# Mixture of experts in a two-block network: the first expert block's gather, its slabs' order and the routing steps rearranged

## The diff under test

The first pair takes the slabs in the later pairs' order (four gate slabs of the largest group, four of the smallest, then the up slabs). Its gather is put in four pieces between the gate slabs, and ScalarE and VectorE alternate between two gathered columns and one slab split. The three counts (before, total of the first half, total) come from three products over shifted columns of a padded one-hot tile instead of five. The routing steps between the counts and `pmat` are fewer, and the order of the two middle groups is worked out later. SyncE waits for, and reads, each group's number only ahead of the first load that needs it. The exponential of the group logits goes ahead of the gather, and the second part of the gather goes ahead of the smallest group's first slab, with the hidden values of the pair made and turned later.

```diff
-            return up_at(t) + (UP_SLABS * (c // 4) + 4 * b + c % 4 if t else UP_SLABS * b + c)
+            return up_at(t) + UP_SLABS * (c // 4) + 4 * b + c % 4
...
-            sp.wait_ge(S["rt_order"], 1)
-            groups = [sp.value_load(order[0:1, p:p + 1], min_val=0, max_val=N_GROUPS - 1) for p in range(N_GROUPS)]
+            groups = {}
+            def group_at(p, ready):
+                sp.wait_ge(S["rt_order"], ready)
+                groups[p] = sp.value_load(order[0:1, p:p + 1], min_val=0, max_val=N_GROUPS - 1)
...
+            group_at(0, 1)
+            for t_ in range(PAIRS):
+                if t_ == IN_GROUP:
+                    group_at(1, 3)
+                    group_at(2, 3)
                 for half in range(2):
                     for b in range(2):
+                        if t_ == half == 0 and b:
+                            group_at(3, 2)
                         for c in range(4 * half, 4 * half + 4):
                             up_load(t_, c, b)
...                       # ScalarE
-            for i in range(2):
+            for i in range(4):
+                gather_hi(2 * i, True)
+                gather_hi(2 * i + 1, True)
                 moe_split_hi(i)
...
-                if t_ == 0 and m == 9:
+                if t_ == 0 and m == 10:
+                    for k in range(KD):
+                        gather_hi(k, False)
                     silu(0, (0, 1), up_index(0, 3, 0) + 1)
                 if t_ == 0 and m == 12:
-                    for k in range(KD):
-                        gather_hi(k, False)
-                if t_ == 1 and m == 1:
                     silu(0, (SMALL,), up_index(0, 3, 1) + 1)
...                       # VectorE, routing: 26 steps from the counts to slot before, 19 after
-            v.tensor_scalar(tn("cneg", 4), total, -1.0, None, ALU.mult)
-            link(v.reduce_max(tn("cmax", 1), total, AX_X))
-            link(v.reduce_max(tn("cmin", 1), tn("cneg", 4), AX_X))
...
+            link(v.scalar_tensor_tensor(out=key, in0=bank(0, 4, 8), scalar=8.0, in1=const("first"), op0=ALU.mult, op1=ALU.add))
+            v.reduce_max(kmax, key, AX_X)
+            link(v.tensor_scalar(far, key, -1.0, None, ALU.mult))
...
+            v.tensor_copy(order[:, 0:1], most).then_inc(S["rt_order"], 1)
...
             place_tokens(0, SLOTS_FIRST)
-            place_tokens(SLOTS_FIRST, SLOTS)
+            v.tensor_copy(order[:, 3:4], fewest).then_inc(S["rt_order"], 1)
...
-            for i in range(2):
+            for i in range(4):
+                gather_lo(2 * i, True)
+                gather_lo(2 * i + 1, True)
                 moe_split_lo(i)
+                if i == 1:
+                    place_tokens(SLOTS_FIRST, SLOTS)
...
+                if t_ == 1 and m == 4:
+                    hidden(0, (1, 0), up_index(0, 7, 0) + 1)
...                       # TensorE
-            pe.matmul(bank(0, 4, 8), const("ones"), group[0], start=True, stop=False)
-            pe.matmul(bank(0, 4, 8), const("ones"), group[1], start=False, stop=True)
-            pe.matmul(bank(0, 4, 0), before, group[0], start=True, stop=True)
-            pe.matmul(bank(0, 4, 4), const("ones"), group[0], start=True, stop=False)
-            pe.matmul(bank(0, 4, 4), before, group[1], start=False, stop=True).then_inc(S["rt_counts"], 1)
+            pe.matmul(bank(0, 12), before, group[:, 4:16], start=True, stop=False)
+            pe.matmul(bank(0, 12), ones, group[:, 0:12], start=False, stop=False)
+            pe.matmul(bank(0, 4, 8), ones, group[:, 4:8], start=False, stop=True).then_inc(S["rt_counts"], 1)
...
+            for k in range(4):
+                gather(k, True)
+            for c in range(4):
+                pe.wait_ge(S["g_lo"], 2 * c + 2)
+                up(0, c, 0)
+                if c < 2:
+                    gather(2 * c + 4, True)
+                    gather(2 * c + 5, True)
+                if c == 2:
+                    turn_places()
+            slot_weight_sums()
             pe.wait_ge(S["sm_done"], 1)
-            pe.wait_ge(S["g_lo"], KD)
-            for c in range(UP_SLABS):
-                up(0, c, 0)
-                if c == 3:
-                    slot_weight_sums()
-                if c == 5:
-                    pe.wait_ge(S["ws_ready"], 1)
-                    for k in range(KD):
-                        gather(k, False)
-            for c in range(UP_SLABS):
-                if c < 4:
-                    pe.wait_ge(S["g_lo"], KD + 2 * c + 2)
+            for k in range(KD):
+                gather(k, False)
+            pe.wait_ge(S["ws_ready"], 1)
+            for c in range(4):
+                pe.wait_ge(S["g_lo"], KD + 2 * c + 2)
                 up(0, c, 1)
-                if c == 4:
-                    turn_hidden(0, (1, 0))
-            turn_hidden(0, (SMALL,))
+            for b in range(2):
+                for c in range(4, UP_SLABS):
+                    up(0, c, b)
+                    if b and c == 5:
+                        turn_hidden(0, (1, 0))
```

More of the change, by code:

```diff
@@ L984, in down_load @@
                 moe_slab(down_index(t_, c, b), expert_rows(t["w_exp_down_2"], t_, b)[:, :, c].rearrange("p a n -> p (a n)"))
-            for b in range(2):
-                for c in range(UP_SLABS):
-                    up_load(0, c, b)
-            for t_ in range(1, PAIRS):
+            group_at(0, 1)
[3 more added lines that the diff above has]
+                    group_at(2, 3)
                 for half in range(2):
                     for b in range(2):
+                        if t_ == half == 0 and b:
+                            group_at(3, 2)
                         for c in range(4 * half, 4 * half + 4):
                             up_load(t_, c, b)
-                for b in (1, 0):
-                    for c in range(DOWN_SLABS):
-                        down_load(t_ - 1, c, b)
+                if t_:
+                    for b in (1, 0):
+                        for c in range(DOWN_SLABS):
+                            down_load(t_ - 1, c, b)
             for b in (1, 0):
@@ L1431, in _ @@
             nc.scalar.activation(tn("rstd", 2), tn("inv", 2), ACT.Sqrt).then_inc(rstd_ready, 1)
+            for h in range(2):
+                act.wait_ge(S["rt_max"], h + 1)
+                nc.scalar.activation(tn("e", 8)[:, 4 * h:4 * h + 4], lg[:, 20 * h:20 * h + 4], ACT.Exp, bias=tn("negm", 2)[:, h:h + 1],
+                                     accum_out=tn("sum", 2)[:, h:h + 1]).then_inc(S["rt_exp"], 1)
             def gather_hi(k, first):
@@ L1438, in gather_hi @@
                     nc.scalar.activation(xg_small[:, k * HALF:(k + 1) * HALF], bank(4 + k % 4, HALF, SEQ), ACT.Copy, scale=col("norm_ffn", k))
-                nc.scalar.activation(xghi[:, at:at + SEQ], bank(k if first else 4 + k % 4, SEQ), ACT.Copy, scale=col("norm_ffn", k)).then_inc(S["g_hi"], 1)
-            for k in range(KD):
-                gather_hi(k, True)
-            act.wait_ge(S["sm_ps"], 1)
-            nc.scalar.activation(smat[:, :], ps[:, 0:5 * SEQ], ACT.Copy).then_inc(S["sm_done"], 1)
+                nc.scalar.activation(xghi[:, at:at + SEQ], bank(4 + k % 4, SEQ), ACT.Copy, scale=col("norm_ffn", k)).then_inc(S["g_hi"], 1)
             def silu(t_, blocks, used):
@@ L1477, in y_hi @@
                     nc.scalar.activation(uhi[:, at:at + 512], bank(Y_BANK[b] + n), ACT.Copy).then_inc(S["yo_hi"], 1)
-            for i in range(2):
+            for i in range(4):
+                gather_hi(2 * i, True)
+                gather_hi(2 * i + 1, True)
                 moe_split_hi(i)
[L1481 to L1486, removed]
+            act.wait_ge(S["sm_ps"], 1)
+            nc.scalar.activation(smat[:, :], ps[:, 4 * 512:4 * 512 + 5 * SEQ], ACT.Copy).then_inc(S["sm_done"], 1)
             act.wait_ge(S["rt_e2"], 1)
@@ L1490, in moe_step @@
             def moe_step(t_, m):
-                if t_ == 0 and m == 9:
+                if t_ == 0 and m == 10:
+                    for k in range(KD):
+                        gather_hi(k, False)
                     silu(0, (0, 1), up_index(0, 3, 0) + 1)
                 if t_ == 0 and m == 12:
-                    for k in range(KD):
-                        gather_hi(k, False)
-                if t_ == 1 and m == 1:
                     silu(0, (SMALL,), up_index(0, 3, 1) + 1)
-                if t_ == 1 and m == 2:
+                if t_ == 1 and m == 4:
                     hidden_hi(0, (1, 0))
-                if t_ == 1 and m == 4:
+                if t_ == 1 and m == 5:
                     hidden_hi(0, (SMALL,))
@@ L1513, in _ @@
                 for m in range((PAIR_UP if t_ < PAIRS else 0) + (PAIR_DOWN if t_ else 0)):
-                    if t_ == 0 and m < 5:
+                    if t_ == 0 and m < 4:
                         continue
@@ L2276, in _, with best @@
             inverse(tn("ss", 8).rearrange("p (q h) -> p h q", h=2), 8)
-            def best(x, name, top):
+            v.memset(tn("group", 16), 0.0)
```

(127 more changed lines are left out.)

4 lines of the change are left out of this document (removed).

## What the kernel has to compute

```python
def hierarchical_moe(xn, ...):
    group_logits = xt @ w_group_router + b_group_router
    p_group, g_sel = lax.top_k(softmax(group_logits), 1)          # one group for each token
    expert_logits = (xt @ w_expert_router + b_expert_router).reshape(n_tok, N_GROUPS, EXPERTS_PER_GROUP)
    in_group = take_along_axis(expert_logits, g_sel[:, :, None], axis=1)[:, 0]
    top_vals, top_idx = lax.top_k(in_group, 2)                    # two experts of that group
    gate = softmax(top_vals) * p_group
    combine = ...                                                 # tokens x 16 experts, mostly zero
    for e in range(N_EXPERTS):
        hidden = silu(xt @ w_exp_gate[e]) * (xt @ w_exp_up[e])
        y = y + combine[:, e:e + 1] * (hidden @ w_exp_down[e])
    return y
```

## The kernel as it stood

| | |
|---|---|
| time, median of 3 runs | 1897.66 us (1897.12 to 1897.87) |
| the profiled execution's own time, and its span | 1899.87 us, 1898.1 us |
| busy over the span: TensorE, VectorE, ScalarE | 1832.3 (97%), 1352.9 (71%), 948.8 (50%) us |
| TensorE busy from 1519 to 1530 us of the span | 2.97 of 11.00 us |
| TensorE busy from 1530 to 1541 us | 7.50 of 11.00 us, granted clock 0.76 |
| TensorE busy from 1541 to 1588 us | 42.57 of 47.00 us, granted clock 0.93 |
| TensorE busy from 1588 to 1880 us | 292.00 of 292.00 us, granted clock 1.00 |

### Profiler output for the unedited kernel

How to read it: one execution, slowest core, us unless ns; L and a number is a source line. 1 busy time by engine, 2 the same in 40 slices (tenths; PEclk the granted TensorE clock), 3 DMA queues, 4 the chain that set the end, 5 groups by cost and what they waited for, 6 DMA issues and landing times.

```text
span 1898.1 us, 31563 instructions
## 1 busy us (share of the span) xinstructions
PE 1832.3 (97%) x12127; PEld 1603.0 (84%) x12127; DVE 1352.9 (71%) x1968; ACT 948.8 (50%) x1476; POOL 0.2 (0%) x4
## 2 busy tenths in 40 slices
PE   4999999999999899999999999999999979999997
PEld 3777777776877799999999999999998966777786
DVE  5788999986676666677666666677777653437797
ACT  3325665763345554455445454455555443336675
POOL 0000000000000000000000000000000000000000
PEclk8999999999999999999999999999999989999999
DMA  9857997977411356666665456665646456779894
GB/s 327 233 178 231 289 287 231 299 239 212 119 55 45 100 167 180 198 183 176 185 194 170 125 169 184 185 187 169 174 128 179 128 178 222 266 275 357 299 360 194
DMA packets 516044, 383.21 MB, mean 202 GB/s; under 512 B 13769, under 2 KB 473170, under 8 KB 515794
## 3 DMA queue, kind: packets, MB, share of 16 engines
q1 hardware_dynamic: 515408, 381.25, 64.8%
q10 hardware_dynamic: 514, 0.30, 0.1%
HBM read 380.45 MB, written 1.05 MB: 201 GB/s over the span
## 4 chain that ended last, share of the span: by engine, by line
PE 90%; DVE 4%; ACT 2%; SPq 1%; DMA 1%; issue 1%; DVEq 0%; ACTq 0%
PE ps L2490 18%; PE ps L2492 18%; PE ps L2491 18%; PE ps L3175 3%; PE ps L3177 3%; PE ps L3176 3%; PE ps L2503 2%; PE ps L2504 2%; PE ps L2505 2%; PE ps L3205 2%; PE ps L3203 2%; PE ps L3204 2%; PE ps L3191 1%; SPq L782 1%; PE ps L3214 1%
## 5 line engine op out<-in xcount | busy, mean ns | idle before, releaser
L2490 PE MATMUL ps<-nhi,hi 128*128 128x258 f32 (+2 forms) x1920 | 588.6, 307 | 0.0
L2492 PE MATMUL ps<-nhi,lo 128*128 128x258 f32 (+2 forms) x1920 | 587.3, 306 | 0.0
L2491 PE MATMUL ps<-nlo,hi 128*128 128x258 f32 (+2 forms) x1920 | 585.3, 305 | 0.0
L1548 DVE TENSOR_TENSOR lo<-raw,hi 128x1024 fp32r<-128x1024 f32 (+2 forms) x388 | 460.5, 1189 | 106.6 <-ACT hi L1022 105.7
L1022 ACT ACTIVATE hi<-raw 128x1024 fp32r<-128x1024 f32 (+2 forms) x388 | 395.6, 1024 | 230.1 <-PE ps L2492 174.3
L2490 PEld LDWEIGHTS ps<-nhi,hi 128*128 128x128 f32 x1920 | 363.7, 189 | 26.2 <-issue 7.2
L2492 PEld LDWEIGHTS ps<-nhi,lo 128*128 128x128 f32 x1920 | 363.0, 189 | 16.9
L2491 PEld LDWEIGHTS ps<-nlo,hi 128*128 128x128 f32 x1920 | 362.9, 189 | 16.3
L2490 PE MATMUL ps<-hhi,hi 128*128 128x256 f32 (+1 forms) x576 | 177.2, 308 | 0.0
L2491 PE MATMUL ps<-hlo,hi 128*128 128x256 f32 (+1 forms) x576 | 176.6, 307 | 0.0
L2492 PE MATMUL ps<-hhi,lo 128*128 128x256 f32 (+1 forms) x576 | 176.6, 307 | 0.0
(11 more groups left out here) (431 smaller groups left out, 2968.9 us busy)
## 6 DMA issues: line engine op xcount, KB each, us to landing
raw<-in_ffn_w_gu SPq DMA_DIRECT2D x176, 512.0 KB, 4.6
modw<-in_w_mod SPq DMA_DIRECT2D x56, 1024.0 KB, 7.5
raw<-in_ffn_w_d SPq DMA_DIRECT2D x64, 512.0 KB, 4.4
raw<-in_w_in SPq DMA_DIRECT2D x36, 512.0 KB, 4.6
raw<-in_w_exp_gate SPq DMA_DIRECT2D x36, 512.0 KB, 5.4
raw_more<-in_w_exp_up SPq DMA_DIRECT2D x36, 512.0 KB, 5.9
mod_early<-in_w_mod SPq DMA_DIRECT2D x16, 1024.0 KB, 10.5
raw<-in_w_exp_down SPq DMA_DIRECT2D x32, 512.0 KB, 7.1
```

Source lines behind the costliest of these rows:

```text
L1548: v.tensor_tensor(lo[:, s], raw[:, s], hi[:, s].bitcast(F32), ALU.subtract).then_inc(lo_ready, 1)
L2490: pe.matmul(bank(u, T), w_hi(u, k), h_, start=(k == 0), stop=False)
L2491: pe.matmul(bank(u, T), w_hi(u, k), l_, start=False, stop=False)
L2492: ins = pe.matmul(bank(u, T), w_lo(u, k), h_, start=False, stop=(k == nk - 1))
```

## On the chip

The edit hardly moved the run time (-0.35%).

The changed kernel took 1891.2 us (median of 6 runs, 1889.61 to 1891.38) against 1897.39 us: a ratio of 0.9965, 95% interval 0.9954 to 0.9977, so it is faster by 4 to 9 us. Its profiled execution has a span of 1889.5 us, 8.6 us less than before.

What follows compares the result with a forecast made beforehand. TensorE was taken to be gapless from 1588 to 1880 us but, in the first pair, waiting for VectorE and ScalarE; 0.4 + 1.1 + 7.3 + 1.0 - 2.7, about 7 us saved, gave 1890.5 us, range 1887.0 to 1894.5.

Steps and rivals of the forecast that it cites:

- What is won in the first pair goes to the end nearly one for one: From 1588 to 1880 us TensorE is busy without a gap, so an earlier first-pair end should carry to the end.
- Two count products fewer save 0.4 us: Ahead of the gather, five count products take about 0.2 us apiece; two fewer save about 0.4 us.
- Fewer routing steps save 1.1 us: VectorE's steps up to the place matrix, 4.2 us: about seven fewer at some 0.15 us save about 1.1 us.
- The weave and the order take away 7.3 us of waits: Gather to pair's end: TensorE's waits for first slab's low part (3.6), first activation (1.0), small activation (2.7) nearly all go.
- The small activation waits because it stands behind a late slab's split on ScalarE: In ScalarE's queue, the small block's activation stands behind the split of a slab not yet landed: a 2.7 us wait.
- It adds 1.5 us ahead of the first slab and 1.2 us ahead of the slot weights, 2.7 us in all: New waits: about 1.5 us for the first slab's split, about 1.2 for slot weights, now behind four splits, not two.
- About 1 us from fewer gathered columns at the lower clock: Fewer of the gather's products should fall in the half-clock stretch, saving about 1 us.
- The strongest way to be slower: Small gaps keep all 48 woven-slab products at lower clock: 7 us lost, time 1900; slower by over 0.2%, chance 0.05.

## Review

### Why the prediction was right in its time, and where its sum was off

The prediction was 1890.5 us, within 1887 to 1894.5, faster by about 7 us; measured were 1891.2 us and a ratio of 0.9965, and in the traces 6.93 us over the stretch where the change acts. The main cause is that the engines' queues of the first pair now stand in the order in which TensorE needs their results: its waits between the gather and the second pair fell from 7.9 to 3.7 us, which is 4.2 of the 6.93 us. Another 1.1 us is the earlier gather, and 1.6 us is shorter work of TensorE, mostly products that no longer run at the lower clock.

Part by part, by taking one away at a time: with the old slab order, second gather and activations put back the stretch was 3.8 us longer (time ratio 0.9978); with the first gather put back ahead of all splits 2.4 us longer (0.9980), of which 2.0 us are products at the lower clock that may be that execution's own; the new routing alone, in the kernel before, made it 1.2 us shorter (0.9990, 0.9980 to 0.9999). These add up to 7.4 us where the whole gave 6.93. The intervals of single times overlap, so this ranking rests on the traces, one execution each; with the old routing put back into the changed kernel the time did not move (0.9962). In that run's one trace the gather began 2.0 us later, but the clock rose earlier (2.0 us less work) and the next pair's slabs landed sooner (1.2 us less waiting for the hidden values), so what the routing is worth within the changed kernel stays open.

- *What is won in the first pair goes to the end nearly one for one*: right. The stretch and the earlier start of it, 6.93 + 1.69 us, make up the whole 8.6 us between the two spans, and the earlier start is no part of the change.
- *Two count products fewer save 0.4 us*: 0.13 us in this pair of traces, where all count products took 1.27 us before and 1.14 after. The clock hid the rest: it fell during the new ones, and the last took 0.57 us where the last of the old took 0.36. In two other runs nearly all of them ran at the lower clock, and there five took 2.09 us and three 1.44, a saving of 0.65 us.
- *Fewer routing steps save 1.1 us*: right within 0.1 us, 4.22 us became 3.23.
- *The weave and the order take away 7.3 us of waits*: right in sum, nearly. The two activations' waits (2.7 and 1.0 us) are gone, and so is one of 0.6 us that the prediction did not name; the wait for the first split is 1.2 us where 3.6 had been.
- *The small activation waits because it stands behind a late slab's split on ScalarE*: right about the place and too simple as a cause. With this one instruction moved ahead of the split in the kernel before, its wait fell from 2.7 to 0.7 us, but the small block's hidden values, behind the same slabs in VectorE's queue, were waited for by 2.2 us instead of 0.6, and the time did not change (1.0000, 0.9991 to 1.0010). That single move gains nothing; the whole new order does.
- *It adds 1.5 us ahead of the first slab and 1.2 us ahead of the slot weights, 2.7 us in all*: the step that failed. These two were 1.2 and 0.7 us, and a third was left out: 1.8 us for the large blocks' hidden values, which the change itself put behind four splits of slabs that land late. With the hidden values moved ahead of two of those splits the wait was gone and the stretch 1.85 us shorter (ratio 0.9947). How long it is goes with the loads: where those slabs landed a median 8.5, 8.0 and 7.3 us after their issue, it was 1.8, 1.4 and 0.6 us. In the run with the move they landed after 7.3 us, so that the move itself is worth 0.7 us there by an estimate.
- *About 1 us from fewer gathered columns at the lower clock*: 1.6 us, and for another reason for the most part. The first gather's products took 6.24 us before and 5.68 after, 0.6 us less. But behind the old wait of 2.7 us eight of the small block's products had taken 1.97 us and the eight turns of the large blocks' hidden values 1.64; after, sixteen such products took 1.88 us and eight turns 1.31. The strongest way to be slower, all 48 products of the first four slabs at the lower clock, did not happen: nine ran at it.

The mis-sized terms were of both signs: 0.27 us too much for the products and 0.1 for the steps, 1.0 us too little for the new waits, and 0.6 us each too little for the waits taken away and the clock. That they cancel is luck, and it is why the time was closer than the terms.

### What to carry to other kernels

When an instruction waits at the head of one queue because a slab is late, look for its successors behind the same slab in the other queues before moving it: moved alone, it hands the wait on. When new work is put into an in-order queue, list what of it depends on loads, and put no result that TensorE needs soon behind it. And count a short stretch from a common instruction in both traces, with its waits apart from its work, since a microsecond or two of an execution's clock, or of the landing of its loads, can hide or feign the effect of a part.

### What the runs showed of the hardware

The granted clock behind the gather's start rose at different places although TensorE was given the same instructions up to there. In the changed kernel the products of the first slab still took 0.43 us each, and the rise came 8.9 us after the gather's start; with the hidden values moved it came 9.3 us after. With the old slab order it came 3.1 us after, among the gathered columns. In the changed kernel's timeline the rise is here (start us, us, engine, line):

```profile
1535.66 0.57 PE L3176 MATMUL ps<-hi,xglo 128*128 128x512 f32 x1
1536.07 0.39 PE L3174 MATMUL ps<-hi,xghi 128*128 128x512 f32 x1
```

and with the old slab order here:

```profile
1529.41 0.56 PE L3142 MATMUL ps<-pmat,uhi 128*128 128x256 f32 x2
1529.81 0.40 PE L3142 MATMUL ps<-pmat,ulo 128*128 128x256 f32 x2
```

All three have a wait of 1.2 to 1.4 us ahead of the first slab. Where the clock had risen ahead of it, it stayed up; where it had not, the next nine or ten products ran at the lower clock, about 2 us. The profiled executions differ by that much without any difference in what TensorE was given up to there.

In the other six of the eight traces the clock rose 3.1 to 5.7 us after the gather's start, while the gather ran. In the two late ones the first half of the gather was over 3.8 us after its start, with the clock still low, and TensorE then waited. In the four kernels that gather all columns at once the wait ahead of the first slab was longer, 2.9 to 3.6 us, and behind it, at once or after up to three products, the clock was low again for seven or eight products although it had risen before.
